# Per-head products on 64x64 quarters of TensorE instead of zero-padded 128x128 pairs, in a two-layer encoder step

### Which function is being tuned?

```python
# even: attention, values of each head (width 64)
o = einsum('bhqk,bqkhd->bqhd', p, v_sel)
# even: GLA, one chunk, per head (key width 64)
o = einsum(qc * exp(b), S) + einsum(where(causal, scores(qc, kc), 0), vc)
S_new = exp(b_last) * S + einsum(kc * exp(b_last - b), vc)
# odd: gated delta rule, one chunk of 64 rows, per head
lower = where(strict, einsum('bhtd,bhsd->bhts', kb, kc) * decay, 0)   # 64 x 64
sol = triangular_solve(eye + lower, [vc * beta, kb * exp(gcum)], unit_diagonal=True)
u, w = sol
v_new = u - w @ S
attn = where(incl, einsum('bhtd,bhsd->bhts', qc, kc) * decay, 0)      # 64 x 64
o = (qc * exp(gcum)) @ S + attn @ v_new
S_new = exp(g_last) * S + (kc * exp(g_last - gcum))^T @ v_new
```

### What was edited?

Head by head: in place of one 128x128 product of a pair there are two 64x64 products, one on the upper rows and columns of the array and one on the lower (`head_rows(par)`). The 64x64 matrices are stored as [128, 64] per pair, without the zeros beside them, so the operations of the other engines on them have half the columns. Transposes of 64x64 blocks become products with the identity. Three pieces of the odd layer also move: `columns` of VectorE from behind tile 5 to behind tile 4, ScalarE's logarithm from behind tile 2 to ahead of the first Tanh, and its square root (with `scalars`) from tiles 11 and 12 to 24 and 25. Cut to its core:

```diff
+        def head_rows(par):
+            return slice(par * CH, (par + 1) * CH)
+        def by_head(b):
+            return bank(b)[:, 0:C_PAIRS * CH].rearrange("p (a t) -> p a t", a=C_PAIRS)
...
             # key_products(c)
                 for p in range(C_PAIRS):
-                    mm(bank(5)[:, p * P:(p + 1) * P], kv[:, p, c, :], kv[:, p, c, :], start=True, stop=True)
+                    for par in range(2):
+                        h = head_rows(par)
+                        mm(by_head(5)[h, p, :], kv[:, p, c, h], kv[:, p, c, h], start=True, stop=True)
                     ins = tr(bank(6)[:, p * P:(p + 1) * P], kv[:, p, c, :], ident[:, :])
...
             # inverse_y(m); query_products, inverse_t, new_values, outputs, gla_* in the same way
-                    ins = mm(bank(4)[:, p * P:(p + 1) * P], level[:, c, p, :], uT[:, c, p, :], start=True, stop=True)
+                    for par in range(2):
+                        h = head_rows(par)
+                        ins = mm(by_head(4)[h, p, :], level[h, c, p, :], uT[h, c, p, :], start=True, stop=True)
...
             # inverse_turn(m); first_inverse and the GLA key_turns in the same way
-                    ins = tr(bank(7)[:, p * P:(p + 1) * P], tT[:, m % NCH, p, :], ident[:, :])
+                    for par in range(2):
+                        h = head_rows(par)
+                        ins = mm(by_head(7)[h, p, :], tT[h, m % NCH, p, :], ident[h, h], start=True, stop=True)
...
             # values(b) of the attention, and values_sample
-                            ins = mm(bank(value_banks[b])[:, p * P:(p + 1) * P], vtok[0:w, kt, p * P:(p + 1) * P],
-                                     pT[0:w, pt_slot(b) + kt, p * P:(p + 1) * P], ...)
+                            for par in range(2):
+                                head = slice(p * P + par * CH, p * P + (par + 1) * CH)
+                                ins = mm(head_outputs(b)[head_rows(par), p, :], vtok[0:w, kt, head],
+                                         pT[0:w, pt_slot(b) + kt, head], ...)
...
-                def bds(dst, src, factor, exps, scale=1.0):        # four VectorE operations, three calls
+                def weighed(dst, src, factor, exps, scale=1.0):    # one operation, three calls
                     ve.wait_ge(s["g_exps"], exps)
-                    for par in range(2):
-                        h = slice(par * B_K, (par + 1) * B_K)
-                        for p in range(B_PAIRS):
-                            ins = stt(dst[h, p, :, par * CH:(par + 1) * CH], ...)
-                    return ins
+                    return stt(dst, pr[:, src:src + B_PAIRS, :], scale, factor, ALU.mult, ALU.mult)
...
                     # gate_args() of ScalarE; gate_logs() at tile 2 is gone
                     link(act_(g[2], g[2], ACT.Exp, scale=-1.0))
-                    act_(g[3], g[3], ACT.Tanh, scale=0.5)
+                    act_(g[2], g[2], ACT.Ln, bias=1.0)
+                    act_(g[3], g[3], ACT.Tanh, scale=0.5).then_inc(s["g_ln"], 1)
...
-                    if t == 5:
+                    if t == 4:
                         columns()
...
-                    if t == 11:
+                    if t == N_CONV:
                         sc.wait_ge(o["recip"], 2)
                         act_(hcol[:, 0:2, :], hcol[:, 0:2, :], ACT.Sqrt).then_inc(o["rstd"], 1)
```

More of the change, by code:

```diff
@@ L228, in build @@
         bd_at = n
-        qe_bd = view(RB, n, B_PAIRS, NCH, P); n += 1280
-        km_bd = view(RB, n, B_PAIRS, NCH, P); n += 1280
-        kl_bd = view(RB, n, B_PAIRS, NCH, P); n += 1280
+        qe = view(RB, n, B_PAIRS, T); n += 1280
+        km = view(RB, n, B_PAIRS, T); n += 1280
+        kl = view(RB, n, B_PAIRS, T)
+        th = view(RB, n, 1280); n += 1280
         r_at = n - 2560
@@ L266, in build @@
         wab = view(RB, n, KT, 40)
-        level = view(RB, n, NCH, C_PAIRS, P); n += 2560
-        lev = view(RB, n, 6, P); n += 768
-        maskI = view(RB, n, P); n += P
+        level = view(RB, n, NCH, C_PAIRS, CH); n += 2560
+        lev = view(RB, n, 6, CH); n += 768
+        maskI = view(RB, n, CH)
+        unit64 = view(RB, n + CH, CH); n += P
         rows8 = view(RB, n, 4, T); n += 4 * T
@@ L292, in build @@
         kv = view(RB, n, C_PAIRS, NCH, P); n += 2560
-        uT = view(RB, n, NCH, C_PAIRS, P); n += 2560
-        Dm = view(RB, n, NCH, C_PAIRS, P); n += 2560
+        uT = view(RB, n, NCH, C_PAIRS, CH); n += 2560
+        Dm = view(RB, n, NCH, C_PAIRS, CH); n += 2560
         At = Dm
         Kl = view(RB, n, NCH, C_PAIRS, P); n += 2560
-        Lm = view(RB, n, NCH, C_PAIRS, P); n += 2560
-        Vb = Lm
+        Lm = view(RB, n, NCH, C_PAIRS, CH)
+        Vb = view(RB, n, NCH, C_PAIRS, P); n += 2560
         csr = view(RB, n, 2, P); n += 2 * P
@@ L302, in build @@
         qv = view(RA, 4480, C_PAIRS, NCH, P)
-        tT = view(RA, 1280, NCH, C_PAIRS, P)
+        tT = view(RA, 1280, NCH, C_PAIRS, CH)
         cring = view(RA, 0, 4, T)
@@ L306, in build @@
         unit = view(RA, 1024, C_PAIRS, P)
-        yT = dn[:, 1, 1280:2304].rearrange("p (s a c) -> p s a c", s=2, a=C_PAIRS)
+        yT = dn[:, 1, 1280:1792].rearrange("p (s a c) -> p s a c", s=2, a=C_PAIRS)
         sq4 = view(rs, 0, 4 * T)
@@ L330, in y_bank, with key_unit @@
             return ((0, 1, 2), (3, 6, 7), (0, 1, 2))[part][i]
+        def head_rows(par):
+            return slice(par * CH, (par + 1) * CH)
+        def by_head(b):
+            return bank(b)[:, 0:C_PAIRS * CH].rearrange("p (a t) -> p a t", a=C_PAIRS)
+        def key_unit(u):
+            return slice(u % NCH * CH, (u % NCH + 1) * CH)
         def odd_bank(t):
@@ L376, in build, with head_outputs @@
         value_banks = (5, 6, 5, 5, 5)
+        def head_outputs(b):
+            return bank(value_banks[b])[:, 0:A_PAIRS * CH].rearrange("p (a t) -> p a t", a=A_PAIRS)
         sample_banks = (6, 7, 0, 1)
@@ L893, in key_turns @@
                     for u in range(10):
-                        ins = tr(PS[:, 1536 + u * P:1536 + (u + 1) * P], kl_bd[:, u // NCH, u % NCH, :], ident[:, :])
+                        for par in range(2):
+                            h = head_rows(par)
+                            ins = mm(PS[h, 1536 + u * CH:1536 + (u + 1) * CH], kl[h, u // NCH, key_unit(u)], ident[h, h],
+                                     start=True, stop=True)
                     ins.then_inc(s["kl_pe"], 1)
@@ L900, in gla_scores @@
                     for u in range(10):
-                        p, c = divmod(u, NCH)
-                        ins = mm(PS[:, 3072 + u * CH:3072 + (u + 1) * CH], km_bd[:, p, c, :], qm[:, p, c * CH:(c + 1) * CH],
-                                 start=True, stop=True)
+                        p, w = u // NCH, key_unit(u)
+                        for par in range(2):
+                            h = head_rows(par)
+                            ins = mm(PS[h, 3072 + u * CH:3072 + (u + 1) * CH], km[h, p, w], qm[h, p, w], start=True, stop=True)
                     ins.then_inc(s["ga_pe"], 1)
@@ L917, in gla_outputs @@
                         p, c = divmod(u, NCH)
-                        mm(PS[:, u * P:(u + 1) * P], km_bd[:, p, c, :], vp[:, u, :], start=True, stop=False)
-                        ins = mm(PS[:, u * P:(u + 1) * P], qe_bd[:, p, c, :], Sg(c if c < 4 else 5)[:, p, :],
-                                 start=False, stop=True)
+                        for par in range(2):
+                            h = head_rows(par)
+                            mm(PS[h, u * P:(u + 1) * P], km[h, p, key_unit(u)], vp[h, u, :], start=True, stop=False)
+                        for par in range(2):
+                            h = head_rows(par)
+                            ins = mm(PS[h, u * P:(u + 1) * P], qe[h, p, key_unit(u)], Sg(c if c < 4 else 5)[h, p, :],
+                                     start=False, stop=True)
                     if half:
@@ L970, in values @@
                             w = min(P, nk - kt * P)
-                            ins = mm(bank(value_banks[b])[:, p * P:(p + 1) * P], vtok[0:w, kt, p * P:(p + 1) * P],
-                                     pT[0:w, pt_slot(b) + kt, p * P:(p + 1) * P], start=(kt == 0), stop=(kt == kts[-1]))
+                            for par in range(2):
+                                head = slice(p * P + par * CH, p * P + (par + 1) * CH)
+                                ins = mm(head_outputs(b)[head_rows(par), p, :], vtok[0:w, kt, head],
+                                         pT[0:w, pt_slot(b) + kt, head], start=(kt == 0), stop=(kt == kts[-1]))
                     ins.then_inc(s["pv_pe"], 1)
@@ L1005, in values_sample @@
                     for kt in range(5):
-                        v = vcache[:, kt, p * P:(p + 1) * P] if kt < 4 else vtok[0:TS, 2, p * P:(p + 1) * P]
-                        ins = mm(bank(value_banks[4])[:, p * P:(p + 1) * P], v, pT[0:P if kt < 4 else TS, kt, p * P:(p + 1) * P],
-                                 start=(kt == 0), stop=(kt == 4))
```

(112 more changed lines are left out.)

22 lines of the change are left out of this document (3 added, 19 removed).

### Where does the old version spend its time?

How to read it: one execution, slowest core, us unless ns; L and a number is a source line. 1 busy time by engine, 2 the same in 40 slices (tenths; PEclk the granted TensorE clock), 3 DMA queues, 4 the chain that set the end, 5 groups by cost and what they waited for, 6 DMA issues and landing times.

```text
span 1445.3 us, 25204 instructions
## 1 busy us (share of the span) xinstructions
PE 1410.2 (98%) x9678; PEld 1378.1 (95%) x9678; DVE 883.1 (61%) x1395; ACT 590.1 (41%) x986; POOL 362.4 (25%) x343
## 2 busy tenths in 40 slices
PE   7999999999999999999999999999999889999998
PEld 7999999999889999999999999989999789999998
DVE  5666655575877666645666655657564556666632
ACT  6333323435654333323433333557333644333322
POOL 4000024776514000023000012539665332000000
PEclk9999999999999999999999999989999999999999
DMA  7655952434414555953555852222222214555751
GB/s 189 175 151 152 277 152 58 123 114 132 127 59 111 152 145 146 246 148 73 160 147 145 225 161 80 88 88 80 68 88 62 88 59 111 152 145 146 189 160 37
DMA packets 324027, 188.21 MB, mean 130 GB/s; under 512 B 10954, under 2 KB 321352, under 8 KB 323964
## 3 DMA queue, kind: packets, MB, share of 16 engines
q1 hardware_dynamic: 322080, 183.22, 46.1%
q0 software_dynamic: 1216, 3.98, 1.0%
q10 hardware_dynamic: 668, 0.15, 0.1%
HBM read 183.22 MB, written 4.11 MB: 130 GB/s over the span
## 4 chain that ended last, share of the span: by engine, by line
PE 92%; DVE 4%; ACT 2%; issue 1%; DMA 0%; ACTq 0%; DVEq 0%
PE PS L628 21%; PE PS L629 21%; PE PS L630 21%; PE PS L754 2%; PE PS L733 2%; PE PS L756 2%; PE PS L755 2%; PE PS L734 2%; PE PS L735 2%; PE PS L1204 2%; PE PS L1187 2%; PE PS L706 1%; PE PS L708 1%; PE PS L707 1%; PE PS L1215 1%
## 5 line engine op out<-in xcount | busy, mean ns | idle before, releaser
L628 PE MATMUL PS<-h_hi,w_parts 128*128 128x320 f32 x1408 | 437.4, 311 | 5.2 <-issue 2.8
L629 PE MATMUL PS<-h_lo,w_parts 128*128 128x320 f32 x1408 | 435.8, 310 | 0.0
L630 PE MATMUL PS<-h_hi,w_parts 128*128 128x320 f32 x1408 | 435.7, 309 | 0.0
L628 PEld LDWEIGHTS PS<-h_hi,w_parts 128*128 128x128 f32 x1408 | 265.0, 188 | 6.6 <-issue 5.0
L629 PEld LDWEIGHTS PS<-h_lo,w_parts 128*128 128x128 f32 x1408 | 265.0, 188 | 0.3
L630 PEld LDWEIGHTS PS<-h_hi,w_parts 128*128 128x128 f32 x1408 | 265.0, 188 | 0.0
L1350 ACT ACTIVATE w_parts<-gu 128x1024 fp32r<-128x1024 f32 x176 | 176.6, 1050 | 162.3 <-PE PS L630 156.6
L628 PE MATMUL PS<-act_hi,w_parts 128*128 128x320 f32 x704 | 217.7, 309 | 0.0
L630 PE MATMUL PS<-act_hi,w_parts 128*128 128x320 f32 x704 | 217.5, 309 | 0.0
L629 PE MATMUL PS<-act_lo,w_parts 128*128 128x320 f32 x704 | 217.5, 309 | 0.0
L1914 DVE TENSOR_TENSOR w_parts<-gu,w_parts 128x1024 fp32r<-128x1024 f32 x176 | 209.2, 1230 | 4.3 <-ACT w_parts L1350 4.1
(11 more groups left out here) (379 smaller groups left out, 2333.0 us busy)
## 6 DMA issues: line engine op xcount, KB each, us to landing
gu<-in_ffn_w_gate SPq DMA_DIRECT2D x88, 512.0 KB, 4.0
gu<-in_ffn_w_up SPq DMA_DIRECT2D x88, 512.0 KB, 5.2
dn<-in_ffn_w_down SPq DMA_DIRECT2D x32, 1408.0 KB, 7.1
gu<-in_od_w_in SPq DMA_DIRECT2D x32, 512.0 KB, 5.0
gu<-in_ev_w_in SPq DMA_DIRECT2D x26, 512.0 KB, 4.8
dn<-in_ev_w_out SPq DMA_DIRECT2D x4, 1024.0 KB, 5.0
dn<-in_od_w_out SPq DMA_DIRECT2D x4, 1024.0 KB, 5.4
RB<-bias_rows POOLq DMA_DIRECT2D x2, 576.0 KB, 6.3
```

Source lines behind the costliest of these rows:

```text
L628: mm(out, w_hi, hi, start=first, stop=False)
L629: mm(out, w_hi, lo, start=False, stop=False)
L630: return mm(out, w_lo, hi, start=False, stop=last)
```

### How long did it take before?

| | |
|---|---|
| time, median of 3 runs | 1447.47 us |
| the profiled execution's own time, and its span | 1447.0 us, 1445.3 us |
| TensorE matmul busy (PE) | 1410.2 us, 98% |
| TensorE weight load busy (PEld) | 1378.1 us, 95% |
| VectorE (DVE), ScalarE (ACT), GpSimd (POOL) | 883.1, 590.1, 362.4 us |
| mean granted TensorE clock, share of full speed | 0.985 |
| odd projection, 1000 to 1129 us: PE busy | 128.20 of 129.00 us, clock 0.97 |
| odd recurrence, 1129 to 1170 us: PE busy | 33.87 of 41.00 us, clock 0.98 |
| even attention and GLA, 365 to 414 us: PE busy | 44.81 of 49.00 us, clock 0.93 |

### What did the forecast say?

TensorE, busy 98% of the span, was taken as the bound. Net about 8 us from the odd quarters, about 2 from moved pieces and 1 to 3 from GLA and value products gave 1435 us, range 1424 to 1451.

### Did it help?

New time over old: 0.9893, so faster.

The changed kernel takes 1433.7 us (median of 4 runs, 1429.82 to 1434.32) where the kernel before takes 1448.03 us: a ratio of 0.9893, 95% interval 0.9879 to 0.9907. The profiled execution took 1433.77 us, with a span of 1432.1 us and a mean granted clock of 0.986 (0.985 before), so the clock is not what made the difference.

The account below looks back on a forecast made before the run.

Parts of the forecast that it names:

- the odd quarters: Odd layer's products by heads: 21 us gained on steps, less shape changes and a key-product loss, net about 8 us.
- A step at 0.43 to 0.6 us, likely 0.5: Triangular inverse in the odd layer: one step as 16 quarter records, estimated from half-array products, against 0.89 us before.
- The way to a slower kernel, quarters that do not overlap: Odd layer: weight loads do not overlap, steps stay 0.85 us, kernel near 1462 us; slower by over 0.2% given 0.17.
- A change of the array's shape at 0.14 to 0.20 us: TensorE in the odd layer: two changes in each of 23 slots cost 8 us; key products make eight per chunk.
- Turns unchanged: Inverse in the odd layer: the 25 turns stay at 0.5 us each.
- All 50 y and t steps gain about 0.39 us: Odd layer's inverse: 50 y and t steps, with 5 query steps, gain about 0.39 us each, 21 us in all.
- off the path: Odd projection: halved VectorE, ScalarE and GpSimd work does not set the time; no gain was counted for it.
- The moved pieces at 2 us: Odd layer: earlier `columns` and logarithm shorten the waits of 2.7 and 1.4 us, about 2 us gained.
- The even layer at 1 to 3 us: Even layer: shorter VectorE work in GLA and the value products give another 1 to 3 us.

### Why was the prediction right, and which sizes were off?

The main cause of the measured gain is that in the odd layer the two heads of a pair now run side by side on two parts of TensorE, which is the engine that sets the time (98% busy before). A step of the triangular inverse, four 128x128 fp32 products, took 0.89 us; the eight 64x64 products that replace it take 0.47. With this part alone the kernel took 1439.68 us, 7.4 us less than before by its ratio. That it is concurrency and not smallness is shown by a run with the same products in another order, all upper halves before the lower ones: its ratio to the kernel before is 0.9969, and that of the whole change 0.9893. In its trace the records of one quarter start 58 ns apart, where a full-width record with twice the columns takes 111, so two quarters one after the other would gain nothing. That run has the narrower work of the other engines too, so this work is not what brings most of the gain.

- **The forecast as a whole.** 1435 us with a range of 1424 to 1451 stood against 1433.7 us. Its parts were 8 us for the odd quarters, 2 for the moved pieces and 1 to 3 for the even layer; alone they measured 7.4, 4.5 and 1.6. The mechanism was right. That the 8 us came out so near is in part luck, as the terms under it, below, were off in both directions.
- **A step at 0.43 to 0.6 us, likely 0.5.** Measured 0.47 us (16 records, 29 ns apart on average), plus 0.14 for the first step behind a full-width product. The step was read from products on half the array: eight records in 0.59 us, where eight full-width ones took 0.89. The Trainium skill, "TensorEngine Tiling (Array Packing)", Key Properties, says that tiles run weight loads and matmuls independently, in parallel; the trace agrees, with a record every 29 ns over two quarters and one every 58 ns on a single quarter. The Trainium skill, "TensorEngine Tiling (Array Packing)", Instruction Overhead, gives about 60 cycles a matmul, which would be 25 ns at 2.4 GHz as an estimate; the trace differs, with 58 ns a record on one quarter, for fp32 and 64 columns, and it is the measurement that counts.
- **The way to a slower kernel, quarters that do not overlap.** It had a record at 53 ns and a step at 0.85 us, and did not happen: steps take 0.47. (By its own terms, 9 us for the turns and 15 for the changes of shape, less 2 on the steps and 4 outside them, it comes to about 1465 us and not 1462.)
- **A change of the array's shape at 0.14 to 0.20 us.** Measured 0.15. The forecast let 23 tiles pay two changes each, 8 us; the three of them that have only key products (9 to 11) were counted again with these, about 1 us too much. The key products change it eight times a chunk, since a full transpose stands behind every two half-width products; forecast 5 us lost net over five chunks, measured 0.77 us a chunk, 3.9 us. With the transposes of each chunk grouped behind its products, six changes fewer, each chunk was 0.90 us shorter and the kernel took 1424.66 us. The Trainium skill, "TensorEngine Tiling (Array Packing)", Key Properties, says that a change of tiling mode drains TensorE; the trace agrees, with 0.15 us for one.
- **Turns unchanged.** 0.49 us before for four transposes of one record, 0.47 after for sixteen records. Right.
- **All 50 y and t steps gain about 0.39 us.** This is the step that was too large. It holds in tiles 14 to 18 (0.45 to 0.56 us a tile, two steps less two changes of shape). In tiles 20 to 23, which have a query product too, the gain is 0.75 us, so the query product brings 0.2 us and not 0.39: its two halves use all 128 rows, which is a third shape and one more change. From tile 24 each tile has six steps that depend on one another through ScalarE and VectorE. Six shortened steps and two changes of shape should leave 6.6 us, as one tile did (tile 24, 6.66 us) with only the odd layer's products changed; tiles 25 to 28 take 7.76 there, against 8.25 before. About 1.1 us of a possible 1.6 us a tile turned into waiting. The timeline after, tile 27:

```profile
1082.63 0.63 PE L1255 MATMUL PS<-ident,RA 64*64 64x64 f32 x16
1082.71 0.36 ACT L1395 ACTIVATE dn<-PS 128x256 f32<-128x256 f32 x1
1082.83 1.30 DVE L2371 SCALAR_TENSOR_TENSOR RB<-RA,RB 128x320 f32<-128x320 f32 x1 [0.59 <-ACT RA L1797]
...
1083.17 0.68 PE L1223 MATMUL PS<-RB 64*64 64x64 f32 x16
...
1083.89 0.39 ACT L1395 ACTIVATE dn<-PS 128x256 f32<-128x256 f32 x1 [0.82 <-PE PS L1223]
1084.06 0.41 DVE L2460 TENSOR_TENSOR RA<-RA,PS 128x256 f32<-128x256 f32 x1
...
1084.61 0.68 PE L1242 MATMUL PS<-RA,dn 64*64 64x64 f32 x16 [0.76 <-DVE RA L2460]
```

  The t step at 1084.61 waits for VectorE's update of t (L2460), which stands in VectorE's queue behind the gating of a z tile (L2371, 1.30 us, not shortened). Before, the same 1.3 us operation was there, and the longer steps covered it. That VectorE's and ScalarE's work there is "off the path" held only for the longer steps. The tile of 6.66 us has the six steps and no gating of a z tile ahead of them, which fits. No run took L2371 away, so its share is read from the traces alone.
- **The moved pieces at 2 us.** They were mis-sized: alone they brought 4.5 us by ratio. The forecast took half of two waits, 2.7 and 1.4 us, without a reason; in the trace of that run both are gone, and 0.5 us of waits for weights with them, so that tile 6 takes 6.05 us in place of 10.01 and tile 13 6.17 in place of 7.81. It also laid both waits to the columns and the logarithm. Ahead of the 1.4 us one stood the two table loads of the square root (1.28 us each), so by the trace this one answers to the moved root. Part is given back: the loads now stand in tiles 24 and 25, where y steps wait for ScalarE. Tile 24 takes 6.66 us with the odd quarters alone and 7.95 in the whole change, and with the moves alone tiles 24 and 25 are 2.3 us longer than before. Tiles 6, 13, 24 and 25 together are 3.3 us shorter; the rest goes with the granted clock, 0.989 on average in those executions against 0.987 (tile 18, same work: 7.97 us at 1.00 and 9.51 at 0.82). The whole change has no such gain of clock (0.987 on average), so what the moves bring in it is not measured apart.
- **The even layer at 1 to 3 us.** Alone it brought 1.6 us, with an interval of 0.1 to 3.0.
- **The recurrence was not in the sum.** From the start of tile 31 to the first output product it takes 47.2 us before and 48.5 after. Its products still stream 128 columns, so two quarters side by side need as long as one full product (new values: 0.54 us before and 0.59 after, start to start), and a change of shape is added. The granted clock there was 0.95 after and 0.98 before, so part of the 1.3 us is the clock: with the same recurrence and a clock of 1.00, in the run with grouped transposes, it took 47.5 us. The quarters gained nothing there.

### What carries over to other kernels?

Block-diagonal products of two heads are worth splitting onto diagonal quarters when both the stationary and the streamed side shrink, and when the two quarters alternate in the queue; keep steps of one array shape together, since each change costs 0.15 us here. Once such steps are halved, look at which evacuation or update comes between two of them, and at what stands ahead of it in that engine's queue: an operation that a long product covered may now set the pace. When a table load is moved, look at what it will stand ahead of in its new place, and compare stretches with the same work before a small difference is laid to an edit: here 1.5 us lost to a lower granted clock stood in one tile in one run and in the next tile in another.

### What did the runs show of the hardware?

- Matmuls for different quarters did not stay in the order of the queue: with all upper halves queued before the lower ones, a record of the t step started at 1051.65 us and records of the y step, ahead of it in the queue, at 1051.70 and later. That lowered the price of the bad order from an expected 0.38 us a step to between 0.16 and 0.2.
- A 64x64 fp32 record with 64 streamed columns starts about 58 ns behind one of its own quarter; with two quarters in turn a step has a record every 29 ns on average.
- Half-width products with the full 128 rows contracted (the key and query products) have the same 0.47 us for 16 records as the quarters, once the change of shape is taken off (16 key records in 0.61 us, 973.72 to 974.33 in the run with grouped transposes): two column halves alone were enough for that gain.
- Products into the upper and the lower half of the same PSUM bank ran side by side; the y step writes all of its eight results to one bank and takes the 0.47 us.
